# Stick-breaking heads mixed with the values as standing operand, two heads per bank, features by tokens

### What is the reference?

```python
def stick_breaking_attention(q, k, v):
    s_len = q.shape[2]
    scale = HEAD_DIM ** -0.5
    outs = []
    for i in range(s_len // Q_BLOCK):          # Q_BLOCK = 128
        end = (i + 1) * Q_BLOCK
        qb = q[:, :, i * Q_BLOCK:end]
        kb, vb = k[:, :, :end], v[:, :, :end]
        z = jnp.einsum('bhqd,bhkd->bhqk', qb, kb).astype(jnp.float32) * scale
        t = i * Q_BLOCK + jnp.arange(Q_BLOCK)
        s = jnp.arange(end)
        mask = s[None, :] < t[:, None]
        log_1m = jnp.where(mask, jax.nn.log_sigmoid(-z), 0.0)
        between = lax.cumsum(log_1m, axis=3, reverse=True) - log_1m
        w = jnp.where(mask, jnp.exp(jax.nn.log_sigmoid(z) + between), 0.0)
        outs.append(jnp.einsum('bhqk,bhkd->bhqd', w.astype(vb.dtype), vb))
    return jnp.concatenate(outs, axis=2)
```

### Which lines change?

For the stick-breaking heads alone, the two operands of the mixing matmul change places: the values (keys by 64 features) are the standing operand and the transposed probabilities (keys by 128 tokens) stream, so that the result is features by tokens. The pair's two heads write partitions 0 to 63 and 64 to 127 of the even unit's bank, alternating over the key blocks. One copy of 128x128 on VectorE then takes both heads straight to `zs`; `lY`, the four transposes of a block and the 128x512 copy behind them fall away. The odd unit's bank is free when it is evicted, and the waits on `l.put` and `l.y` of this attention go or name the copies instead.

```diff
-    def pe_put(e, l, soft, i):
-        y = yn[i] if soft else lY[i % 2]
-        last = ("l.fin", l, soft, 16 * i + 15 if soft else 8 * i + 7)
-        pe_turned(e, ("put", l, soft, i), ("l.y", l, soft, i), last, [y[:, blk_(k)] for k in range(4)], ("l.put", l, soft, i))
+    def pe_put(e, l, i):
+        pe_turned(e, ("put", l, i), ("l.y", l, i), ("l.fin", l, True, 16 * i + 15), [yn[i][:, blk_(k)] for k in range(4)],
+                  ("l.put", l, i))
...
             for u in mixed:
                 _, _, i, _ = unit(soft, u)
-                pe_turned(e, ("tn", l, soft, u), ("l.fin", l, soft, u), l_prob(l, soft, u),
+                until = l_evict(l, soft, u) if not soft and u % 2 else ("l.fin", l, soft, u)
+                pe_turned(e, ("tn", l, soft, u), until, l_prob(l, soft, u),
                           [lC[u % 4][:, blk_(k)] for k in range(i + 1)], ("l.turn", l, soft, u))
             for x in beside(soft, p, True):
                 pe_beside(e, l, *x)
-            for u in mixed:
+            if mixed and not soft:
+                pe_two_turned(e, l, mixed[0])
+            for u in mixed if soft else ():
                 _, _, i, val = unit(soft, u)
-                if not soft and u % 8 == 0:
-                    e.wait_ge(*on("l.sv", l, i))
                 e.wait_ge(*on(*l_evict(l, soft, u)))
                 for k in range(i + 1):
                     ins = mm(e, pa.at(("tn", l, soft, u))[:, 0:64], lP[u % 2][:, blk_(k)], val(k), k == 0, k == i)
                 ins.then_inc(up("l.mix", l, soft, u), 1)
             i = put_at(soft, p)
-            if i is not None:
-                pe_put(e, l, soft, i)
+            if soft and i is not None:
+                pe_put(e, l, i)
...
+    def pe_two_turned(e, l, u):
+
+        i = u // 8
+        if u % 8 == 0:
+            e.wait_ge(*on("l.sv", l, i))
+        b = pa.at(("tn", l, False, u))
+        for x in range(2):
+            e.wait_ge(*on(*l_evict(l, False, u + x)))
+        for k in range(i + 1):
+            for x in range(2):
+                val = unit(False, u + x)[3]
+                ins = mm(e, b[64 * x:64 * x + 64, 0:128], val(k), lP[x][:, blk_(k)], k == 0, k == i)
+                if k == i:
+                    ins.then_inc(up("l.mix", l, False, u + x), 1)
...
         elif what == "cpc":
             i, = k
-            if i == 3:
-                e.wait_ge(*on("l.put", l, False, 2))
...
         elif what == "sbze":
-            e.wait_ge(*on("l.y", l, False, NB - 1))
+            e.wait_ge(*on("l.fin", l, False, 30))
...
     def dve_mixed(e, l, soft, p):
 
         us = (2 * p, 2 * p + 1)
+        if not soft:
+            i, h = divmod(us[0], 8)
+            for u in us:
+                e.wait_ge(*on("l.mix", l, soft, u))
+            e.tensor_copy(zs[:, h // 2, blk_(i)], pa.at(("tn", l, soft, us[0]))[:, 0:128]).then_inc(up("l.fin", l, soft, us[0]), 1)
+            return
         bs = [pa.at(("tn", l, soft, u))[:, 0:64] for u in us]
-        if not soft:
-            for u, b in zip(us, bs):
-                i, h = divmod(u, 8)
-                if h == 0 and i >= 2:
-                    e.wait_ge(*on("l.put", l, soft, i - 2))
-                e.wait_ge(*on("l.mix", l, soft, u))
-                e.tensor_copy(lY[i % 2][:, 64 * h:64 * h + 64], b).then_inc(up("l.fin", l, soft, u), 1)
-            return
```

More of the change, by code:

```diff
@@ L2472, in act_layer @@
         act_attend(e, l, True)
-        e.wait_ge(*on("l.y", l, True, NB - 1))
+        e.wait_ge(*on("l.y", l, NB - 1))
         e.wait_ge(*on("l.sbz2", l, 3))
@@ L2682, in dve_beside, with dve_put @@
                 stt(e, zs[:, c, :], q[:, :], 0.5, zs[:, c, :], ALU.mult, ALU.mult).then_inc(up("l.sbz2", l, c), 1)
[L2684 to L2692, removed]
+    def dve_put(e, l, i):
+        bv = pa.at(("put", l, i))[:, :].rearrange("p (m t) -> p m t", m=4)
+        zv = zs[:, 4:8, blk_(i)]
+        e.wait_ge(*on("l.put", l, i))
+        e.wait_ge(*on("l.nz", l, 3))
+        tt(e, zv, bv, zv, ALU.mult).then_inc(up("l.y", l, i), 1)
     def dve_attend(e, l, soft):
@@ L2719, in dve_attend @@
             i = put_at(soft, p)
-            if i is not None:
-                dve_put(e, l, soft, i)
+            if soft and i is not None:
+                dve_put(e, l, i)
             for x in beside(soft, p, False):
```

### What does the profiler show before the change?

The page is one execution under the profiler, slowest core; times in us unless marked ns, Lnnn a source line. Parts: engine busy times, 40 slices in busy tenths (PEclk is TensorE's granted clock), DMA queues, the critical chain, the costliest instruction groups (busy, mean ns, idle before and its releaser), DMA issues.

```text
span 3193.7 us, 34392 instructions
## 1 busy us (share of the span) xinstructions
PE 2846.3 (89%) x13127; PEld 2178.2 (68%) x13127; DVE 2057.2 (64%) x2787; ACT 1452.8 (45%) x1837; POOL 791.6 (25%) x266
## 2 busy tenths in 40 slices
PE   3986899489999999999999986979799989888998
PEld 1444664468778877887777774866677767666776
DVE  4235641579989999999899985276444434755443
ACT  1124230067777676676677762234233223433431
POOL 0202500034454444445444530100000200000002
PEclk7996559589999999999999997989799999889999
DMA  6123111168898888888989893311111222111111
GB/s 242 54 71 110 70 53 54 38 266 354 344 365 354 349 355 315 344 347 350 362 355 360 345 351 126 120 53 45 62 54 54 106 85 87 55 54 53 54 53 53
DMA packets 105629, 584.34 MB, mean 183 GB/s; under 512 B 7824, under 2 KB 19088, under 8 KB 78448
## 3 DMA queue, kind: packets, MB, share of 16 engines
q1 hardware_dynamic: 91952, 531.91, 42.9%
q0 software_dynamic: 11888, 41.30, 3.5%
q10 hardware_dynamic: 1616, 8.82, 0.7%
HBM read 565.23 MB, written 25.69 MB: 185 GB/s over the span
## 4 chain that ended last, share of the span: by engine, by line
PE 51%; DVE 28%; DMA 8%; issue 7%; ACT 5%; POOL 0%; ACTq 0%; DVEq 0%; SPq 0%; POOLq 0%
PE ps L150 48%; DVE t_wl L154 13%; DMA t_w<-in_exp_w_down 6%; DVE t_ms L158 2%; ACT t_wh L170 2%; PE ps L2102 2%; DVE t_xt L154 2%; DVE t_a L162 1%; DVE t_ac L154 1%; ACT L170 1%; DVE t_cst L154 1%; DVE t_ms L162 1%; ACT t_a L170 1%; DMA t_xT<-in_xT 1%; DVE t_a L154 1%
## 5 line engine op out<-in xcount | busy, mean ns | idle before, releaser
L150 PE MATMUL ps<-t_wh,t_xt 128*128 128x512 f32 x3168 | 1026.3, 401 | 30.0 <-DVE t_wl L154 20.6
L170 ACT ACTIVATE t_wh<-t_w 128x2048 fp32r<-128x2048 f32 x396 | 749.0, 1920 | 321.3 <-PE ps L150 134.1
L154 DVE TENSOR_TENSOR t_wl<-t_w,t_wh 128x2048 fp32r<-128x2048 f32 x330 | 784.9, 2433 | 111.4 <-ACT t_wh L170 111.0
L150 PEld LDWEIGHTS ps<-t_wh,t_xt 128*128 128x128 f32 x3168 | 599.1, 189 | 189.9 <-DVE t_wl L154 37.3
L150 PE MATMUL ps<-t_wl,t_xt 128*128 128x512 f32 x1584 | 626.8, 396 | 0.0
L154 POOL TENSOR_TENSOR t_wl<-t_w,t_wh 128x2048 fp32r<-128x2048 f32 x66 | 350.4, 5309 | 377.5 <-ACT t_wh L170 377.5
L150 PE MATMUL ps<-t_hh,t_ph 128*128 128x512 f32 x800 | 332.8, 416 | 24.5 <-DVE t_hl L154 22.5
L150 PEld LDWEIGHTS ps<-t_wl,t_xt 128*128 128x128 f32 x1584 | 300.1, 189 | 70.5
L154 POOL TENSOR_TENSOR t_pl<-t_w,t_ph 128x1024 fp32r<-128x1024 f32 (+1 forms) x32 | 75.1, 2348 | 1052.6 <-ACT t_ph L170 1052.6
L150 PE MATMUL ps<-t_hl,t_ph 128*128 128x512 f32 x800 | 324.7, 406 | 0.0
L150 PE MATMUL ps<-t_hh,t_pl 128*128 128x512 f32 x800 | 322.7, 403 | 0.0
(11 more groups left out here) (367 smaller groups left out, 3871.5 us busy)
## 6 DMA issues: line engine op xcount, KB each, us to landing
t_w<-in_exp_w_up SPq DMA_DIRECT2D x132, 2048.0 KB, 8.5
t_w<-in_exp_w_down SPq DMA_DIRECT2D x66, 2048.0 KB, 9.1
t_w<-in_w_in SPq DMA_DIRECT2D x27, 2048.0 KB, 7.6
t_w<-in_ada_w SPq DMA_DIRECT2D x12, 2048.0 KB, 8.0
t_w<-in_w_out SPq DMA_DIRECT2D x6, 2048.0 KB, 8.4
t_yl<-yrd POOLq DMA_DIRECT2D x8, 1024.0 KB, 13.1
t_w<-in_cmp_w SPq DMA_DIRECT2D x4, 2048.0 KB, 7.8
xd<-t_xT ACTq DMA_DIRECT2D x2, 2048.0 KB, 7.0
```

The costliest lines, as they stand in the source:

```text
L150: return e.matmul(out, lhsT, rhs, start=start, stop=stop, skip_group_check=True)
L154: return e.tensor_tensor(out, a, b, op)
L170: return e.activation(out, a, f, bias=bias, scale=scale, accum_out=acc)
```

### What were the times without the change?

| | |
|---|---|
| time, median of 3 runs | 3191.77 us (3188.01 to 3196.9) |
| profiled execution: time | 3195.58 us |
| profiled execution: span | 3193.7 us |
| mean granted TensorE clock | 0.905 |
| busy in the span | PE 2846.3, PEld 2178.2, DVE 2057.2, ACT 1452.8, POOL 791.6 us |
| chain that ended last | PE 51%, DVE 28%, DMA 8%, issue 7%, ACT 5% |

### What did the forecast say?

TensorE and VectorE were taken to alternate on the path in the stick-breaking stretches, so only part of each saving counts. 2.5 + 2 + 4 + 8, about 16 us, gave 3176 us, range 3156 to 3190.

### What happened to the run time?

The edit saved 0.52% of the run time.

The changed kernel takes 3174.94 us (median, 3174.63 to 3176.61) against 3192.89 us for the kernel before with its runs on the same occasion: ratio 0.9948, 95% interval 0.9933 to 0.9963. Timed again later it took 3172.64 us, ratio 0.9943 (0.9930 to 0.9957). By the ratios it is 17 to 18 us faster.

A forecast was written before the change was run, and what follows sets the result against it.

The forecast's parts named there:

- VectorE 2.5: Stick-breaking copies on VectorE: 19.3 us become 9 us, about a quarter of that counting, 2 to 3 us.
- transposes 2: TensorE loses 32 block-end transposes, below 4 us at the mix's pace, half on the path: 2 us.
- the mix 4: Mixing matmuls on TensorE: if the two column halves overlap, up to 19 us leave; 4 us counted for that chance.
- waits 8: TensorE's transposes and scores wait less for small copies and banks, with the odd bank free at eviction: 8 us.
- No loss: Mixing matmuls streaming 128 columns under a 64-column load take about 0.11 us each, against 0.118 us before.
- The estimate of 0.28 us a copy: Each of the 32 new 128x128 copies on VectorE takes about 0.28 us, judged by the 128x128 operations around them.
- The clock, named in the forecast only as a risk: In the stick-breaking stretches the clock, already 0.83, falls further as waits move rather than vanish; part of the 3203 us case.
- The forecast's case for the other side: New matmuls don't hide loads, cost 0.17 us each, mix 16 us longer, clock falls: 3203 us; chance of slower 0.09.

### Why was the prediction right in its number and wrong in its parts?

The forecast was 3176 us, in a range of 3156 to 3190; the measured median is 3174.9 us, against 3192.9 for the kernel before (ratio 0.9948, interval 0.9933 to 0.9963). The direction and the size were right. The sum behind them was not: four terms (VectorE 2.5, transposes 2, the mix 4, waits 8) made 16 us, and the experiments give them other sizes.

The main cause is the shorter mix on TensorE, and it is shorter because the two heads now work at the same time on the two halves of TensorE's columns. The mixing matmuls of both layers kept TensorE busy for 26.8 us instead of 44.3, sixteen records in 1.09 us instead of 1.89. Two comparisons give what this is worth in time. The kernel with the new mix and one copy a pair, but with the block-end transposes left in, is at 0.9977; the same with the old operands, one head after the other, is at 1.0015: 0.38%, 12 us, give or take 4. And from the kernel before without the block-end transposes (0.9986) to the changed kernel (0.9948 and 0.9943), a step that also merges the copies and frees the odd bank, it is 12 to 14 us, give or take 5. So some 12 of the 18 us come with the new mix. In the profiled stick-breaking stretches alone the same two comparisons give 13.9 and 7.1 us; the rest of each whole time lies in other stretches, at another clock.

- **"No loss" for a record: right, and 4 us for the chance of an overlap: the term that was sized worst, by a factor of three.** The forecast set the new record at about 0.11 us beside 0.118 us for the old one. In the trace the records on one half of the columns start 0.109 us apart, the old ones 0.112 us. It then said that up to 19 us would leave TensorE if the halves overlapped, and counted only 4 us for it. They do overlap, and 17.5 us left: that is where the 12 us come from.
- **The overlap of the two column halves is real.** In the changed kernel the two heads' records start 0.007 us apart, pair by pair. The Trainium skill ("TensorEngine Tiling (Array Packing)", Key Properties) says that different tiles of the array can load and multiply in parallel; these starts agree. With all of the first head's matmuls ahead of the second's the mix takes 33.6 us instead of 26.8, and about half of the records still overlap. What the better order gives the kernel is less sure: the profiled stick-breaking stretches are as long without it (200.8 and 200.7 against 201.0 and 200.7 us), at a higher granted clock (0.91 against 0.88), and 3 us come in the tail; the whole times differ by 6 to 7 us by the ratios, give or take 6.
- **The shorter load of the standing operand did not speed up one half.** The Trainium skill ("TensorE: Matmul & The Clock Gate", section on LDWEIGHTS) says that a load's time goes with its columns. For the mix the median load fell from 192 ns with 128 columns to 137 ns with 64. That agrees in direction, though the fall is to 0.71 and not to one half, and the transposes' loads of 128 columns took 141 ns. With half the columns to load, records on the same half still start 0.109 us apart.
- **8 us from waits: wrong.** TensorE waited 18.3 us for the small copies before and 22.5 us for the one copy after, and for the odd head's eviction on VectorE 8.9 us before and 21.9 after. In all it stood idle for 72.4 us of the stick-breaking stretches instead of 61.8: with less work of its own, TensorE waits more for VectorE, not less, and that takes back half of the 21.9 us that it is less busy. The release of the odd bank gave nothing that a trace shows: with that bank held until the copy, the time from the first scan to the end was 1113.6 us against 1114.4. The transposes' idle time at a block's end was read rightly, but it moves to the scores behind them, which wait for the same copies: without the block-end transposes the transposes' waits for the copy fall from 13.2 to 7.6 us and the scores' rise from 7.3 to 14.9 with the new mix, and with the old mix they fall from 11.3 to 7.1 and rise from 7.0 to 13.2. At such a place of the changed kernel it reads:

```profile
2201.06 2.08 PE L150 MATMUL ps<-t_qk 64*128 64x512 f32 x4 [2.73 <-DVE t_xT L2742]
```

- **2 us for the transposes on TensorE and part of 2.5 us for the big copies: too small for the whole time, about right for the stretches.** With the new mix, putting the block-end transposes and their 128x512 copy back cost 8 to 11 us by the medians and 7 in the profile, 0.9 of it in the stick-breaking stretches and the rest in softmax and dense stretches at a lower granted clock. Left out of the kernel before, the same work was worth 3 to 5 us, and 4.2 us of the stick-breaking stretches. Whether it is worth more once TensorE's mix is short is not shown: the whole times lean that way within their intervals, the stretches themselves the other way.
- **2 to 3 us from fewer copies: the sign was wrong for the copies alone.** One 128x128 copy a pair in the kernel before, with the odd bank free early, made it 4 to 5 us slower (1.0015, interval 1.0006 to 1.0025). The likely reason is that VectorE then waits for both heads' mix, 49.8 us instead of 42.7. In the changed kernel this wait is 41.9 us, as short as before, and the copies take 9.2 us instead of 12.6; what that gives at the end no run shows alone. The estimate of 0.28 us a copy was right: 0.285 us.
- **The clock, named in the forecast only as a risk, helped: partly luck.** The dense stretches of the hybrid layers, untouched, took 188.0 instead of 191.7 us and 107.6 instead of 110.6 us, at a granted clock of 0.95 instead of 0.93 and 0.94 instead of 0.91. The changed kernel had 188.0 and 107.6 us there in both of its profiled executions, and so had the variant with the odd bank held. No term stood for these 6.7 of the 19.2 us, and without them the sum of 16 us would have been too high: the stick-breaking stretches gave 11.3 us. That an overlap counted at a third and 8 us of waits that never came add up to the measured gain is luck as well. How an earlier stretch decides the clock of a later one is not settled by these runs.

The forecast's case for the other side was 3203 us, with loads that are not hidden and a new record of 0.17 us. It did not come: the records on one half start 0.109 us apart.

### What carries over to other kernels?

When one operand of a small matmul is 64 wide and the other 128, compare what it costs with either standing: here 64 standing and 128 streamed started a record every 0.109 us against 0.112 us for the reverse, so the swap alone gave next to nothing on TensorE. But it lets two such matmuls go to the two halves of a bank's partitions and work at the same time: 26.8 us when they were issued in turn and 33.6 us one head after the other, against 44.3 us. Look also at which layout the next step wants, since the swap may remove a transpose. Merging two copies into one makes it wait for both producers: beside the old mix the kernel with one copy a pair was 4 to 5 us slower, so try such parts alone and together.

### What did the runs show that was not expected?

The granted clock in dense stretches behind the edited ones, whose instructions are the same, came out at one of two values. The first layer's took 191.7 us in the kernel before, 191.4 and 191.8 us in its two variants and 191.9 us in the kernel with the transposes put back, but 187.9 to 188.0 us in all the others; the last stretch took 107.6 us in the changed kernel, with the odd bank held and with the transposes put back, and 110.5 to 110.6 us in the rest. Only the changed kernel was profiled twice, with the same lengths both times; each other kernel has one profiled execution, so that a kernel always gets the same value is likely but not shown. Steps of 3 to 4 us of this kind are as large as the effects looked for here, so a part of a change is better read from the stretch that it touches than from the whole time alone.

In the stick-breaking stretches a shorter mix and a higher clock were exchanged for each other: TensorE was busy 164.7 us of the first one at 0.91 with one head after the other, and 165.1 us at 0.88 with the heads in turn, and the stretches were equally long.
